# Fox attention scores as 64-row tiles of two heads side by side, and the forget gates' sums as one product a head of high and low parts

**Profile.** The page is one execution under the profiler, slowest core; times in us unless marked ns, Lnnn a source line. Parts: engine busy times, 40 slices in busy tenths (PEclk is TensorE's granted clock), DMA queues, the critical chain, the costliest instruction groups (busy, mean ns, idle before and its releaser), DMA issues.

```text
span 1807.2 us, 24618 instructions
## 1 busy us (share of the span) xinstructions
PE 1709.3 (95%) x9450; PEld 1035.0 (57%) x9451; DVE 800.8 (44%) x1133; ACT 614.5 (34%) x799; POOL 40.9 (2%) x77
## 2 busy tenths in 40 slices
PE   8999999999999999999999999999999998999996
PEld 8899997788999898876333333332323222333332
DVE  7854446645444657877332232222222223222224
ACT  6755555554555456643121121111111111111112
POOL 3000001000000210000000000000000000000000
PEclk9999999999999999999999999999999999999998
DMA  9535555412555544347999999999999998999994
GB/s 315 185 142 186 187 187 176 152 48 94 186 187 187 189 143 140 133 131 302 381 428 428 429 429 428 428 428 428 429 429 428 429 418 355 429 428 429 429 429 182
DMA packets 88230, 537.26 MB, mean 297 GB/s; under 512 B 10880, under 2 KB 13032, under 8 KB 63592
## 3 DMA queue, kind: packets, MB, share of 16 engines
q1 hardware_dynamic: 82568, 533.23, 73.4%
q10 hardware_dynamic: 5600, 3.15, 0.7%
HBM read 535.31 MB, written 1.05 MB: 297 GB/s over the span
## 4 chain that ended last, share of the span: by engine, by line
PE 65%; DMA 20%; DVE 8%; ACT 3%; issue 2%; ACTq 1%; PEldq 0%; SPq 0%; DVEq 0%
PE psA L2184 24%; DMA expert_ring<-in_expert_w_up 20%; PE psA L538 13%; PE psB L498 12%; PE psB L521 4%; PE psA L521 2%; PE psB L509 2%; DVE w_low L461 2%; PE psA L2190 1%; PE psB L382 1%; PE psB L2213 1%; PE psA L2175 1%; PE psB L1556 1%; DVE normed L2693 1%; DVE normed L2695 1%
## 5 line engine op out<-in xcount | busy, mean ns | idle before, releaser
L2184 PE MATMUL psA<-expert_ring,gathered_T 128*64 128x512 f32 x1024 | 452.1, 597 | 21.0 <-DMA expert_ring<-in_expert_w_up 20.5
L2185 PE MATMUL psA<-expert_ring,gathered_T 128*64 128x512 f32 x1024 | 452.1, 597 | 0.0
L461 DVE TENSOR_TENSOR w_low<-panel_ring,w_high 128x1024 fp32r<-128x1024 f32 x244 | 296.2, 1223 | 204.2 <-ACT w_high L454 203.4
L454 ACT ACTIVATE w_high<-panel_ring 128x1024 fp32r<-128x1024 f32 x244 | 254.5, 1055 | 270.9 <-PE psA L538 104.7
L2184 PEld LDWEIGHTS psA<-expert_ring,gathered_T 128*64 128x64 f32 x1024 | 137.1, 137 | 328.5 <-issue 282.5
L2184 PE MATMUL psA<-expert_ring,activated_T 128*64 128x512 f32 x512 | 233.4, 598 | 7.4 <-DMA expert_ring<-in_expert_w_down 5.2
L2185 PE MATMUL psA<-expert_ring,activated_T 128*64 128x512 f32 x512 | 233.4, 598 | 0.0
L498 PE MATMUL psB<-hT_high,w_high 128*128 128x256 f32 x712 | 202.3, 284 | 0.0
L498 PE MATMUL psB<-hT_high,w_low 128*128 128x256 f32 x712 | 201.5, 283 | 0.0
L498 PE MATMUL psB<-hT_low,w_high 128*128 128x256 f32 x712 | 201.5, 283 | 0.0
L2692 DVE TENSOR_SCALAR normed<-psA 128x512 f32<-128x512 f32 x32 | 22.1, 692 | 377.2 <-PE psA L2185 377.2
(11 more groups left out here) (479 smaller groups left out, 2463.1 us busy)
## 6 DMA issues: line engine op xcount, KB each, us to landing
expert_ring<-in_expert_w_up SPq DMA_DIRECT2D x128, 2048.0 KB, 22.6
expert_ring<-in_expert_w_down SPq DMA_DIRECT2D x64, 2048.0 KB, 20.8
panel_ring<-in_mlp_w SPq DMA_DIRECT2D x32, 2048.0 KB, 7.9
panel_ring<-in_w_in SPq DMA_DIRECT2D x11, 2048.0 KB, 8.0
panel_ring<-in_fox_w_in SPq DMA_DIRECT2D x6, 2048.0 KB, 8.4
panel_ring<-in_lru_w_in SPq DMA_DIRECT2D x3, 2048.0 KB, 13.2
panel_ring<-in_lru_w_out SPq DMA_DIRECT2D x2, 2048.0 KB, 16.3
panel_ring<-in_fox_w_out SPq DMA_DIRECT2D x2, 2048.0 KB, 8.0
```

Source lines behind the costliest of these rows:

```text
L454: A.activation(part_rows(k.w[n % BUFFERS][0], view), view, ACT.Copy).then_inc(s.w_high, 1)
L461: V.tensor_tensor(w[1], view, w[0].bitcast(F32), ALU.subtract).then_inc(s.w_low, 1)
L2184: M.matmul(ps[0:SLOTS], lhsT, rhs[0], **flags)
L2185: return M.matmul(ps[SLOTS:P], lhsT, rhs[1], **flags)
```

**Timings so far.**

| what | value |
|---|---|
| median of 3 runs (lowest to highest) | 1809.05 us (1808.72 to 1809.27) |
| profiled execution, its span | 1807.2 us |
| TensorE busy | 1709.3 us, 95% |
| VectorE busy | 800.8 us, 44% |
| ScalarE busy | 614.5 us, 34% |
| chain that ended last | PE 65%, DMA 20%, DVE 8%, ACT 3% |

**Computes.**

```python
q = rms_norm(heads(q), q_gain)
k = rms_norm(heads(k), k_gain)
v = heads(v)
log_f = jax.nn.log_sigmoid((f_logit + b_f).astype(jnp.float32))
c = jnp.cumsum(log_f, axis=1).transpose(0, 2, 1)
...
    s = jnp.einsum('bhqd,bhkd->bhqk', qb, k).astype(jnp.float32) * scale
    s = s + cb[..., :, None] - c[:, :, None, :]
    s = jnp.where(k_pos[None, :] <= q_pos[:, None], s, NEG_INF)
    p = jax.nn.softmax(s, axis=-1)
    return jnp.einsum('bhqk,bhkd->bhqd', p.astype(v.dtype), v)
```

**Patch.** Keys are evicted whole, by VectorE alone, with no zero rows. The score product of a head takes the 64 rows that the head owns, and the products of the two heads of a pair alternate, on rows 0 to 63 and 64 to 127, into two banks. The gates are computed on 128 partitions, four copies of the 16 heads 32 rows apart; after the scan VectorE copies the first 128 columns to the front (the first query block uses columns 0 to 127, the second 0 to 255, together 384), rounds all to fp32r, and in two of the four copies puts the rest that the rounding left. A head's selector holds -1 in its high row and its low row of one half, so that one fp32r product of 384 columns a head adds the gates for both query blocks. GpSimd builds the selector ahead of the loop. In the loop ScalarE's copy of the transposed scores moves behind the exponentials of the next pair, and VectorE's division by the softmax sums behind the next mask and maxima. Counts of semaphores change with it, also in three places of later stages that are not shown.

```diff
@@ -1078,19 +1078,21 @@
         sb = lambda n, shape: k.sb(n, shape, ctx=c)
         self.nat = [sb(n, [P, TT, D]) for n in ("q_nat", "k_nat", "v_nat")]
         self.qT = sb("qT", [P, KD, T])
-        self.kTz = sb("kT_padded", [P, NH, T])
-        self.c_sel = k.hT[:].rearrange("p k t -> p (k t)").rearrange("p (h t) -> p h t", t=P)
-        self.cT = sb("cum_log_f", [P, T])
+        self.kT = sb("kT", [P, KD, T])
+        self.c_sel = k.sb("minus_one_rows", [P, NH, P], F32R, ctx=c)
+        self.cT = flat(k.hT[:])[:, 0:3 * P]
+        self.c_parts = k.sb("cum_log_f_parts", [P, 3 * P], F32R, ctx=c)
         self.mask = sb("causal", [P, 3 * P])
         self.score = [sb(f"scores{i}", [P, 2, 3 * P]) for i in range(2)]
         self.pT = sb("pT", [P, 4, 3 * P])
         self.wf = sb("w_f", [P, KD, NH])
-        self.bf = sb("b_f", [NH, 1])
+        self.wf4 = flat(self.qT[:])[:, 0:KD * P].rearrange("p (k n) -> p k n", k=KD)
+        self.bf = sb("b_f", [P, 1])
         self.ss = sb("qk_stats", [P, 3, 2, TT * NH])
         self.nm = sb("minus_max", [P, NH, 3])
         self.den = sb("softmax_sums", [P, NH, 2])
         self.sq = k.xn[:, :, 0:512]
-        self.lf = sb("log_f_work", [NH, 2, T])
+        self.lf = sb("log_f_work", [P, 2, T])
         self.r_diag = sb("r_diagonal", [P, TT, P])
         self.r2 = sb("r_squared_per_column", [P, TT])
         self.gain8 = sb("q_gain_eighth", [P, 1])
@@ -1099,19 +1101,25 @@
 def fox_pool(k, f):
     G, s, pool = k.nc.gpsimd, k.s, k.pool
     G.wait_ge(s.hT_ready, 6)
-    G.memset(f.kTz[:], 0.0).then_inc(*pool.step())
+    G.memset(f.bf[:], 0.0).then_inc(*pool.step())
+    f.bf_zeroed = pool.last()
+    G.memset(f.wf4, 0.0).then_inc(*pool.step())
     G.memset(f.mask[:], 0.0).then_inc(*pool.step())
-    G.memset(f.cT[:], 0.0).then_inc(*pool.step())
+    G.memset(f.c_sel[:].bitcast(F32), 0.0).then_inc(*pool.step())
     G.wait_ge(*pool.last())
     for at in (0, 2 * P):
         G.affine_select(out=f.mask[:, at:at + P], in_=f.mask[:, at:at + P], compare_op=ALU.is_ge, fill=NEG, base=0,
                         pattern=[[-1, P]], channel_multiplier=1).then_inc(s.fox_masks, 1)
-    G.wait_ge(s.f_products, 1)
-    G.wait_ge(s.h_low, TT * 3)
-    G.memset(f.c_sel, 0.0).then_inc(*pool.step())
+    for group in range(4):
+        G.wait_ge(*pool.last())
+        G.affine_select(out=f.c_sel[:], in_=f.c_sel[:].bitcast(F32), compare_op=ALU.not_equal, fill=-1.0, base=-32 * group,
+                        pattern=[[-1, NH], [0, P]], channel_multiplier=1).then_inc(*pool.step())
     G.wait_ge(*pool.last())
-    G.affine_select(out=f.c_sel, in_=f.c_sel, compare_op=ALU.not_equal, fill=-1.0, base=0,
-                    pattern=[[-1, NH], [0, P]], channel_multiplier=1).then_inc(s.fox_masks, 1)
+    G.sem_inc(s.fox_masks, 1)
+    G.wait_ge(s.late, 144)
+    for group in range(4):
+        G.tensor_copy(f.wf4[:, :, 32 * group:32 * group + NH], f.wf[:]).then_inc(*pool.step())
+    f.wf_spread = pool.last()
 
 
 def transpose_pe(k, src, j0, n, ps, ident):
@@ -1154,13 +1162,13 @@
         product_nat(k, FOX, i, k.psB[0], [1])
     for j in range(1, 4):
         project(j)
-    M.wait_ge(s.late, 96)
+    M.wait_ge(*f.wf_spread)
     M.wait_ge(s.x_updated, 4)
     for c in range(KD):
-        last = M.matmul(k.psA[0:NH, 0, 0:T], f.wf[:, c, :], k.hT[:, c, :], start=(c == 0), stop=(c == KD - 1))
+        last = M.matmul(k.psA[:, 0, 0:T], f.wf4[:, c, :], k.hT[:, c, :], start=(c == 0), stop=(c == KD - 1))
     M.wait_ge(s.r_spread, 4)
     for tt in range(TT):
-        last = M.matmul(k.psA[0:NH, 1, tt * P:(tt + 1) * P], k.ones[:, 0:NH], f.r_diag[:, tt, :], start=True, stop=True)
+        last = M.matmul(k.psA[:, 1, tt * P:(tt + 1) * P], k.ones[:], f.r_diag[:, tt, :], start=True, stop=True)
     last.then_inc(s.f_products, 1)
     for j in (4, 5):
         project(j)
@@ -1170,25 +1178,27 @@
         M.wait_ge(s.evicted, 5 + 2 * g)
         transpose_pe(k, f.nat[0], 4 * g, 4, k.psB[0], k.ident[:])
         M.wait_ge(s.qk_normed, 2)
-        M.wait_ge(s.evicted, 6 + 2 * g)
+        M.wait_ge(s.evicted, 6)
         if g:
             M.wait_ge(s.nat_evicted, 2)
         transpose_pe(k, f.nat[1], 4 * g, 4, k.psB[1], k.ident[:])
-    M.wait_ge(s.cum_f, 1)
+    M.wait_ge(s.cum_f, 2)
     M.wait_ge(s.fox_masks, 3)
     for g in range(PAIRS + 2):
         if g < PAIRS:
             if g == PAIRS // 2:
-                M.wait_ge(s.evicted, 10)
+                M.wait_ge(s.evicted, 8)
                 M.wait_ge(s.nat_evicted, 4)
             S = k.psA[:, 2 * (g % 2):2 * (g % 2) + 2, :]
             if g >= 2:
                 M.wait_ge(s.scores_read, g - 1)
-            for i, h in enumerate((2 * g, 2 * g + 1)):
-                for t0, s1, at in ((0, P, 0), (P, T, P)):
-                    out = S[:, i, at:at + s1]
-                    M.matmul(out, f.qT[:, h // 2, t0:t0 + P], f.kTz[:, h, 0:s1], start=True, stop=False)
-                    last = M.matmul(out, f.c_sel[:, h, :], f.cT[:, 0:s1], start=False, stop=True)
+            half = slice(0, 64), slice(64, P)
+            for i in range(2):
+                M.matmul(S[:, i, 0:3 * P], f.c_sel[half[i], 2 * g + i, :], f.c_parts[half[i], :], start=True, stop=False)
+            for t0, s1, at in ((0, P, 0), (P, T, P)):
+                for i in range(2):
+                    last = M.matmul(S[:, i, at:at + s1], f.qT[half[i], g, t0:t0 + P], f.kT[half[i], g, 0:s1],
+                                    start=False, stop=(t0 == P))
             last.then_inc(s.scores, 1)
         else:
             stay_busy(k, k.psA[:, 0, :], 1, 384)
@@ -1201,7 +1211,7 @@
             if g == PAIRS:
                 stay_busy(k, k.psA[:, 0, :], 1)
             M.wait_ge(s.softmaxed, g)
-            M.wait_ge(s.evicted, 8 + min(g, 2))
+            M.wait_ge(s.evicted, 8)
             if g >= 2:
                 M.wait_ge(s.nat_evicted, 4)
             if g >= 3:
@@ -1228,8 +1238,11 @@
 def fox_act(k, f):
     A, s, a, act = k.nc.scalar, k.s, k.a, k.act
     A.wait_ge(s.hT_ready, 6)
+    A.wait_ge(*f.bf_zeroed)
     with k.nc.allow_non_contiguous_dma(reason="one value per partition"):
-        A.dma_start(f.bf[:], a["fox_b_f"][0].rearrange("(n o) -> n o", o=1)).then_inc(s.late, 16)
+        for group in range(4):
+            A.dma_start(f.bf[32 * group:32 * group + NH, :],
+                        a["fox_b_f"][0].rearrange("(n o) -> n o", o=1)).then_inc(s.late, 16)
     A.dma_start(f.wf[:], a["fox_w_in"][0][:, 3 * D:].rearrange("(k p) n -> p k n", p=P)).then_inc(s.late, 16)
 
     def highs(m0, m1):
@@ -1254,7 +1267,7 @@
         highs(7 + 4 * j, 11 + 4 * j)
     evict(3)
     A.wait_ge(s.f_scaled, 1)
-    A.wait_ge(s.late, 96)
+    A.wait_ge(s.late, 144)
     A.activation(f.lf[:, 0, :], f.lf[:, 1, :], ACT.Abs, bias=f.bf[:]).then_inc(s.f_read, 1)
     A.wait_ge(s.f_read, 1)
     A.activation(f.lf[:, 0, :], f.lf[:, 0, :], ACT.Exp, scale=-1.0).then_inc(*act.step())
@@ -1271,15 +1284,8 @@
         chunks = slice(4 * g, 4 * g + 4)
         A.wait_ge(s.nat_T, 1 + 2 * g)
         A.activation(f.qT[:, chunks, :], by_four(k.psB[0]), ACT.Copy, scale=f.gain8[:]).then_inc(s.evicted, 1)
-        A.wait_ge(s.nat_T, 2 + 2 * g)
-        A.activation(f.kTz[64:P, 8 * g + 1:8 * g + 8:2, :], by_four(k.psB[1])[64:P], ACT.Copy,
-                     scale=k.col("k_gain", 1)[64:P]).then_inc(s.evicted, 1)
     highs(27, 28)
     for g in range(PAIRS + 1):
-        if g >= 1:
-            b = 2 * ((g - 1) % 2)
-            A.wait_ge(s.scores_T, g)
-            A.activation(f.pT[:, b:b + 2, :], k.psB[(g - 1) % 2][:, :, 0:3 * P], ACT.Copy).then_inc(s.pT_copied, 1)
         if g < PAIRS:
             sc = f.score[g % 2]
             A.wait_ge(s.maxed, g + 1)
@@ -1288,6 +1294,10 @@
                     last = A.activation(sc[:, i, cols], sc[:, i, cols], ACT.Exp, bias=f.nm[:, h, j:j + 1],
                                         accum_out=f.den[:, h, j:j + 1])
             last.then_inc(s.softmaxed, 1)
+        if g >= 1:
+            b = 2 * ((g - 1) % 2)
+            A.wait_ge(s.scores_T, g)
+            A.activation(f.pT[:, b:b + 2, :], k.psB[(g - 1) % 2][:, :, 0:3 * P], ACT.Copy).then_inc(s.pT_copied, 1)
     for g in range(2):
         A.wait_ge(s.nat_T, 5 + g)
         A.activation(h_parts(k)[0][:, 4 * g:4 * g + 4, :], by_four(k.psB[g]), ACT.Copy).then_inc(s.o_high, 1)
@@ -1320,19 +1330,27 @@
         V.wait_ge(*dve.last())
         V.tensor_reduce(dst, f.sq.rearrange("p t (h d) -> p t h d", d=HD), axis=AX.X, op=ALU.add).then_inc(*dve.step())
     V.wait_ge(s.f_products, 1)
-    V.tensor_copy(f.lf[:, 1, :], k.psA[0:NH, 0, 0:T]).then_inc(*dve.step())
-    V.wait_ge(*dve.last())
-    V.tensor_tensor(f.lf[:, 1, :], f.lf[:, 1, :], k.psA[0:NH, 1, 0:T], ALU.mult).then_inc(s.f_scaled, 1)
+    V.tensor_copy(f.lf[:, 1, :], k.psA[:, 0, 0:T]).then_inc(*dve.step())
+    V.wait_ge(*dve.last())
+    V.tensor_tensor(f.lf[:, 1, :], f.lf[:, 1, :], k.psA[:, 1, 0:T], ALU.mult).then_inc(s.f_scaled, 1)
     V.wait_ge(s.f_read, 1)
```

(40 more changed lines are left out.)

**Estimate beforehand.** TensorE set the loop's pace; afterwards a 7.9 us cycle over two pairs would. Savings of 4.6 and 0.8 us less 0.9 make 4.5; less 1.9 for gates, net 2.6: 1806.5 us, 8 times in 10 between 1802.5 and 1810.5.

**After the run.** The kernel needs nearly the same time, 0.25% more.

The changed kernel takes 1815.00 us (median of 20 runs, 1809.86 to 1819.34), the kernel before 1810.37 us on the same chips (20 runs, 1805.81 to 1813.94). The ratio is 1.0025, 95% interval 1.0017 to 1.0033: slower by 0.25%, where 1806.5 us was forecast. The profiled execution spans 1813.9 us beside 1807.2 us. TensorE is busy 1707.7 us, VectorE 803.5, ScalarE 611.7, GpSimd 47.4 (40.9 before).

The account below looks back on a forecast made before the run.

Parts of the forecast that it names:

- no change or a small gain: Whole kernel: chance 0.47 of ending within 0.2% of the time before, 0.38 of faster by over 0.2%.
- a gain of 4.5 us in the loop: Attention loop: 4.6 us saved over some seven pairs, first mask 0.8 us earlier, last pair giving back 0.9 us.
- the gate operations' 1.9 us: Gate chain before the loop: four added VectorE operations, one of 128 and three of 384 columns, all delaying TensorE.
- the narrow scores: Loop, scores of a pair: 0.82 us in place of 2.63 if the row halves overlap, 1.64 us if not.
- the new cycle of the loop: Loop, from scores to the scores two pairs on: 7.9 us, about 3.95 us a pair where one took 4.61.
- the latencies: Loop, last term of the cycle over two pairs: about 0.4 us in its 7.9 us.
- The two gate products: Loop, scores of a pair: a 384-column gate product at about 0.17 us, counted once in the pair's 0.82 us.
- the strongest way to a slower end: Loop: TensorE at 1.2 GHz, 10.7 us for two pairs, end near 1814 us; slower by over 0.2%: chance 0.15.

**Why the prediction was wrong.**

Forecast was 1806.5 us, no change or a small gain; measured was 1815.00 us, 0.25% slower than the kernel before. The main cause is that the narrow score products did shorten the attention, but three losses outside those products outweighed them: GpSimd's building of the selector slowed VectorE's weight splits, four added gate operations lay on the chain to TensorE, and TensorE's clock fell behind its new waits. All three were removed in turn: with idle products keeping TensorE fed in the loop the kernel took 1811.45 us, with the selector built on 16 columns as well 1807.05 us, and with the four added gate operations behind the weight splits 1803.08 us, 0.49% below the kernel before (ratio 0.9951, interval 0.9938 to 0.9965).

The step that failed is the sum that netted a gain of 4.5 us in the loop and the gate operations' 1.9 us to 2.6 us less: it had no term for the building of the selector, and none for a low clock. In the profiled execution the attention ended 6.2 us later instead, 8.8 us from the forecast: 3.9 us behind the slow splits, 1.4 us of low clock behind the gates, and 3.4 us that the loop took longer than with the clock held. That leaves little to the other terms.

**Right in the main: the narrow scores and the new cycle of the loop.** The prediction had the loop bound by a cycle over two pairs (mask, maxima, exponentials, copy, values, transposes, next scores) of 7.9 us at full clock. Measured were 7.94 us from 377.48 to 385.42 us, at the full clock, and 7.95 us with the loop filled. That the sum is so close is in part luck: the scores took 1.05 us for 0.82, values and transposes 2.22 for 1.98, the copy 0.70 for 0.82, and the latencies less than 0.1 for 0.4. The score products of a pair's two heads, on rows 0 to 63 and 64 to 127, overlap: their eight records, two for each fp32 product, take 0.68 us, where six times the 0.22 us that 128 columns took in the kernel before make 1.3 us in a row. The two gate products took 0.37 us, not the 0.17 us assumed. From first mask to last division the loop takes 36.4 us with the clock held, 39.8 us before. With all three losses removed the profiled attention ended 4.2 us earlier than before, against the 4.5 us forecast for it.

**Right: the price of the gate operations, less the clock behind them.** Forecast were 1.9 us on the chain to TensorE; the chain has 1.98 us more. Not forecast was that TensorE, which now waits 3.86 us there in place of 1.60, comes back at 1.2 GHz and needs 15.32 us for products that took 13.96 us. With the operations moved behind the splits the wait was 1.90 us. In a kernel that had the other two losses removed the products then took 13.96 us again; in one with this change alone they took 15.52 us. So the added wait of the gate operations is shown, and that their removal spares the low clock is not.

**Missed: a term left out of the sum.** The prediction gave GpSimd's building of the selector no price. But its four selects over 2048 columns run from 288.1 to 298.2 us, and the three weight splits of VectorE beside them took 7.20 us instead of 3.89. TensorE ran out of split weights before 305 us, and the gate products began 3.9 us later, some 1.9 us of it TensorE's wait and 1.7 us the low clock behind that wait. The four selects alone, added to the kernel before, did the same (7.56 us for the splits, gate products 4.1 us later, ratio 1.0014, interval 1.0003 to 1.0024). With the clock held in the loop, taking them away was worth 4.4 us. The Trainium skill, in SBUF — State Buffer, section "Who interferes with whom", says that a VectorE instruction with two SBUF inputs contends with a GpSimd instruction that reads SBUF, and not with one that only writes it. This case agrees on both halves: the split reads two tensors, and where GpSimd only wrote zeros, over 4096 columns in 3.52 us earlier in the kernel before, the split beside it took 1.22 us, while beside the selects one took up to 3.02 us. That it is the reading, and not the select as such, a plain copy bears out from the other side: in the kernel with the small selector one of GpSimd's four copies of 128 by 128 took 1.26 us where they began beside a VectorE product of two SBUF inputs, and the other three 0.29 us each. VectorE's product took its 1.23 us there, so a copy that slows VectorE is not shown.

**Missed: the clock, priced as the unlikely case.** The prediction named a loop at 1.2 GHz as the strongest way to a slower end, near 1814 us, and gave any slower end a chance of 0.15. By its own figures that end lay near 1816 us: 2.8 us more in each of three and a half cycles makes 9.8 us on top of 1806.5. That 1815.00 us lies so near is partly luck, as the slow splits and the gates make up more of it than the loop. The clock did fall, but behind waits, and also outside the loop. Ahead of the loop TensorE has done the scores of the first two pairs by 369.5 us and waits 4.5 us for the first exponentials (2.1 us in the kernel before); then it has 0.57 of its clock. Inside the loop it waits for ScalarE's copy in every other pair, 1.4 to 1.5 us each, and the clock fell again at 391 us. In the kernel before TensorE was never idle from 368 to 396 us, and its clock there was 1.00. How much is lost differs from run to run: 39.8 us for the loop in the profiled run of the changed kernel, 45.2 and 45.3 us in those of two kernels with the same loop, against 36.4 us when filled. In the longest case TensorE ran 16 us at a granted clock of 0.52 while it counted as busy for 15.6 of them. This fits that the small selector alone, which gave back its 3.9 us ahead of the loop, moved the median by only 0.8 us. The Trainium skill, in TensorE: Matmul & The Clock Gate, section "What's actually happening", says that "the default state is throttled, and activity releases the throttle". The traces agree in that in the attention the low level, 0.50 of 2.4 GHz, was met behind waits of TensorE and never in the unbroken work between them in the kernel before. But not each wait was followed by it: of two waits of 1.4 us in the loop of the changed kernel the second was and the first was not. And in the longest case activity did not release it for 16 us, while in the projections behind the gates it was back after some 3 us; why stays open.

**What to carry to other kernels.**

When a change shortens TensorE's work in a stage where TensorE sets the pace, ask first what will set it afterwards, and whether the waits that appear cost clock; a few idle products in those waits were worth 3.6 us here. A constant that GpSimd builds "in its own time" was not free here while VectorE did operations of two SBUF inputs that feed TensorE: build it narrow and let another engine spread it, or, untried here, time it for VectorE's idle stretches. Remove such losses together before judging: any one of the three fixes alone left this kernel level with or slower than before, and all three made it 0.49% faster.

**What had not been expected of the hardware.**

- Full busy time can hide half speed: 15.6 of 16 us busy at a granted clock of 0.52, in a loop where the score products of a pair of heads took up to 1.28 us there and 0.68 us at the clock of 1.00.
- Four selects of 128 by 2048 fp32 took 10.0 us on GpSimd, and stretched VectorE's 1.22 us splits to as much as 3.02 us; a fill with zeros of the same or double width beside them did not. It also goes the other way, with GpSimd held back: two selects of 128 by 128 took 2.13 us beside such VectorE operations in the kernel with the small selector, and 0.58 us where they ran almost clear of them in the changed kernel.
- The number of partitions hardly counted on VectorE: the same subtraction over 256 columns took 0.42 us on 16 partitions in the kernel before and 0.44 us on 128 in the changed one, and one over 384 columns on 32 partitions 0.55 us.
